# Sorting the experts of a two-layer MoE by row count: full units, shared units, and a reordered recurrence

## The chip, the core and the metric

The kernel runs on one NeuronCore of a Trainium2 chip, as one launch. Its engines have queues of their own and meet at semaphores: TensorE (PE, with its weight loads as PEld), VectorE (DVE), ScalarE (ACT), GpSimd (POOL) and SyncE (SP, which only issues transfers). The metric is the device time of one execution in microseconds (us); lower is better. Everything is float32.

## The reference, cut to what matters

Two layers of a hybrid block run over 256 latent tokens and 256 context tokens. Each layer mixes tokens in three branches (RWKV-7 recurrence, neighbourhood attention, mLSTM), and then applies a mixture of 64 experts, of which each token takes 8:

```python
eidx = lax.top_k(jnp.where(emask, sel, NEG_INF), TOP_K)[1]     # 8 of 64 experts
...
hg = jnp.einsum('td,edf->tef', hs, w_gate)
hu = jnp.einsum('td,edf->tef', hs, w_up)
routed = jnp.einsum('tef,efd->td', jax.nn.silu(hg) * hu * gates[:, :, None], w_down)
```

w_gate and w_up are 1024 x 128 for each expert, w_down is 128 x 1024. Layer 0 routes 512 tokens (4096 rows of expert work), layer 1 only the 256 latent ones (2048 rows). Evaluated on its inputs (seed 0), the reference gives these row counts: in layer 0 the fullest expert has 122 rows and 27 experts have more than 64; in layer 1 the fullest has 105 and 2 have more than 64.

The recurrence works on chunks of 64 tokens. Within a chunk and for each of two directions it inverts a triangular 64 x 64 matrix per head in six doubling levels, each of which needs the matrix masked for its level.

## The kernel before, in words

The program is a chain of stages with all engines meeting between them. Three of them are touched.

`stage_rwkv_scan` (L1038 and on) has 8 chunk steps in a layer, each for the two directions d. DVE masks the products M (L1189), ACT copies their parts to `sc_at` (L1110), DVE masks those six times (`levels`, L1196), and the doubling levels m = 0 to 5 go round PE (X, L1274), DVE (`correct`, L1202), PE (L1298, L1300) and ACT (L1125). Between the levels DVE prepares the next chunk (`cumulate` after m = 1, `operands` after m = 2 and 3).

`stage_dispatch` picks experts, ranks the rows of each expert, and GpSimd writes each token's number into a table `places` at row rank, column expert (L1609). PE computes the shared expert in the same stage. The largest count sets how many passes of 128 slots the next stage makes; it is 1 in both layers here.

`stage_experts` takes the 64 experts one after the other, in 8 loop bodies of 8 units. A unit is one expert with 128 slots:

- SP loads its 1.5 MB of weights into a ring of 4 (`xp_ring`, L1838), once the unit 4 before it has been multiplied.
- POOL gathers its token rows into a ring of 4 (`xp_xg`, L1871), and scatters its result rows (L1844). POOL's order is gather(u+4), scatter(u); a scatter first waits for the result rows in SBUF (`xp_out0`, `xp_out1`).
- PE transposes the rows (`turn`, L1917, 8 instructions), multiplies them with the two first weights (`gate_up`, L1925; the weights are the stationary side, 16 matmuls of 128 columns, which the trace shows as 32 instructions, two for each float32 matmul), and with the third (`down`, L1936, 4 instructions of 512 columns). Its order in unit u is turn(u+1), gate_up(u), down(u-1).
- ACT copies transposed rows out (L1956) and the sigmoid (L1962), DVE multiplies (L1989, L1991), and both copy the result rows out (L1968 and L1997).

`stage_combine` reads the result rows back (L2027).

Of the kernel before, what the change touches and what calls it, by code (L numbers as in the profile page):

```python
# [20 lines left out]
P = 128  # L21
D = 1024
# [21 lines left out]
SLOTS = 128  # L44
NO_TOKEN = 1 << 20
# [970 lines left out]
def stage_rwkv_scan(nc, k, l, pr, pn, sg, aa, kk, ka, y):  # L1016
# [11 lines left out]
    per_step = dict(gates=1, exps=1, feats=1, mats=1, turned=1, masked=1, parts=1, tok=1, cmask=2, x=6, xi=6, nn=5,  # L1028
# [4 lines left out]
    with ExitStack() as ctx:  # L1033
# [59 lines left out]
        with nc.Block(no_gpsimd_drain=True) as block:  # L1093

            @block.scalar
            def _(act):
                def exponentials(seg, i):
                    for d in range(2):
                        w(act, d, "gates", seg, i)
                        incl, excl, prime = (F, E, R) if d == 0 else (Z, R, E)  # L1100
                        act.activation(wl[i % 2][d][:], F[d][:, :, L - 1], ACT.Exp, scale=-DECAY)
                        act.activation(ex[d][:, 0], incl[d][:], ACT.Exp, scale=-DECAY)
                        act.activation(ex[d][:, 1], excl[d][:], ACT.Exp, scale=-DECAY)
                        act.activation(ex[d][:, 2], incl[d][:], ACT.Exp, scale=DECAY)
                        act.activation(ex[d][:, 3], prime[d][:], ACT.Exp, scale=-DECAY).then_inc(sem[d]["exps"].sem, 1)

                def step(seg, i):
# [5 lines left out]
                    for d in range(2):  # L1113

                        w(act, d, "turned", seg, i)
                        act.activation(bk[d][:, 0:HEADS:2], psBK[d][0], ACT.Copy)
                        act.activation(bk[d][:, 1:HEADS:2], psBK[d][1], ACT.Copy)
                        act.activation(uv[d][HD:P, 0:HEADS:2], psV[d][0][HD:P], ACT.Copy)
                        act.activation(uv[d][0:HD, 1:HEADS:2], psV[d][1][0:HD], ACT.Copy
                                       ).then_inc(sem[d]["tok"].sem, 1)  # L1120
                    for m in range(1, 6):
                        for d in range(2):
                            w(act, d, "nn", seg, i, m)
                            if m < 5:
                                act.activation(N[d][:], psN[d], ACT.Copy)  # L1125
                            act.activation(NT[d][:], psNT[d], ACT.Copy).then_inc(sem[d]["nout"].sem, 1)
                        if m == 1 and i + 1 < NCH:
                            exponentials(seg, i + 1)
# [9 lines left out]
                with act.Fori(0, 2) as seg:  # L1138
                    exponentials(seg, 0)
# [4 lines left out]
            def _(dve):  # L1144
# [40 lines left out]
                def step(seg, i):  # L1185
                    for d in range(2):
                        w(dve, d, "mats", seg, i)
                        for o in range(2):
# [3 lines left out]

                    def levels(d, first, end):
                        lev = k.cst(f"lev{d}").rearrange("p (m n) -> p m n", m=6)
# [3 lines left out]
                        return last  # L1198

                    def correct(d, m):  # L1200
                        w(dve, d, "x", seg, i, m + 1)
                        dve.tensor_tensor(N[d][:] if m == 0 else XI[d][:], psX[d], eye, ALU.add  # L1202
                                          ).then_inc(sem[d]["xi"].sem, 1)

                    for d in range(2):
                        w(dve, d, "parts", seg, i)
                        levels(d, 0, 1)
                        dve.drain()
                        dve.tensor_tensor(NT[d][:], cm[d][:, 0], eye, ALU.add).then_inc(sem[d]["cmask"].sem, 1)
                        if d == 0:  # L1210
                            levels(0, 1, 6).then_inc(sem[0]["cmask"].sem, 1)
                    correct(0, 0)
                    levels(1, 1, 6).then_inc(sem[1]["cmask"].sem, 1)
                    correct(1, 0)
                    for m in range(1, 6):
                        for d in range(2):
                            correct(d, m)
                        if i + 1 < NCH:

                            if m == 1:  # L1220
                                for d in range(2):
# [26 lines left out]
            def _(pe):  # L1248
# [6 lines left out]
                def step(seg, i):  # L1255
# [7 lines left out]
                    for m in range(6):  # L1263
                        for d in range(2):

                            if m == 0:
                                wp(d, "cmask", seg, i)
                            elif m > 1:
                                wp(d, "nout", seg, i, m - 1)
                            else:  # L1270
                                wp(d, "xi", seg, i, 1)
                                wp(d, "cmask", seg, i, 2)
                            for h, hp, r in heads:
                                last = pe.matmul(psX[d][r:r + HD, hp], cm[d][r:r + HD, m, hp],  # L1274
# [3 lines left out]
                        if m == 0:  # L1278
                            for d in range(2):
# [964 lines left out]
```

## Time and profile before

| | |
|---|---|
| median of 3 runs | 4053.21 us (4039.53 to 4056.08) |
| profiled execution | 4057.57 us, span 4055.5 us |
| PE busy in the span | 3009.0 us (74%) |
| VectorE, ScalarE, GpSimd busy | 1377.3, 920.1, 376.4 us |
| mean granted TensorE clock | 0.852 |
| HBM read | 458.53 MB |

The span runs from the first to the last instruction; the execution's own time is 2 us longer. A busy share is an average over stages with different limits, so a change in one stage is read from that stage: from what its engines wait for there.

### The profile page before, as it was taken

Reading aid. Unit: us, or ns where it says so; the run is one execution under the profiler, and the core shown is the slowest. Engines: PE = TensorE matmul, PEld = TensorE weight load, DVE = VectorE, ACT = ScalarE, POOL = GpSimd, SP = SyncE. Lnnn points to the kernel's source line nnn. Section 1 sums busy time; section 2 is a strip of 40 time slices with the busy share of each in tenths; the row PEclk is TensorE's granted clock in tenths of the full one; section 3 lists DMA queues with packets and bytes.
Section 4 is the critical chain, followed back from the end, with each engine's and each line's share of the span. In section 5 each row is a group of like instructions: output and inputs, shape, how many; then the busy total and the mean of one; then the engine's idle time right before and its main releaser. Section 6 shows DMA issues by size and latency. Waiting matters only on the chain. (4 is left out here: it accounts for less than half of the span.)

```text
span 4055.5 us, 59050 instructions
## 1 busy us (share of the span) xinstructions
PE 3009.0 (74%) x23346; PEld 2005.4 (49%) x23346; DVE 1377.3 (34%) x2939; ACT 920.1 (23%) x1990; POOL 376.4 (9%) x590
## 2 busy tenths in 40 slices
PE   3999765476749996699883999665476759679995
PEld 1444332265624443477772443322465637567774
DVE  1000855765641113111115001755756531211113
ACT  1001332433310002122221001324233300122221
POOL 0000000000000000433330000000000000233331
PEclk8999776687869997899996999766687879889997
DMA  5443000000012101478874311000000032167775
GB/s 235 196 187 149 18 11 11 11 3 3 2 78 109 64 19 56 156 286 309 290 275 196 124 62 62 11 0 22 2 3 3 2 151 97 50 243 271 274 253 207
DMA packets 78616, 456.54 MB, mean 113 GB/s; under 512 B 30896, under 2 KB 34352, under 8 KB 48720
## 3 DMA queue, kind: packets, MB, share of 16 engines
q1 hardware_dynamic: 39376, 403.17, 26.6%
q0 software_dynamic: 39040, 50.53, 3.6%
q8 instruction: 147, 2.41, 0.3%
q14 instruction: 53, 0.43, 0.0%
HBM read 458.53 MB, written 81.03 MB: 133 GB/s over the span
## 5 line engine op out<-in xcount | busy, mean ns | idle before, releaser
L1925 PE MATMUL xp_psG<-xp_xt,xp_ring 128*128 128x128 f32 x4096 | 503.9, 284 | 33.6 <-ACT xp_xt L1956 33.6
L1925 PEld LDWEIGHTS xp_psG<-xp_xt,xp_ring 128*128 128x128 f32 x4096 | 493.3, 200 | 44.5 <-ACT xp_xt L1956 36.9
L421 PE MATMUL win_ps<-h,win_ring 128*128 128x512 f32 x1024 | 449.2, 599 | 43.8 <-DMA win_ring<-in_win 43.8
L421 PEld LDWEIGHTS win_ps<-h,win_ring 128*128 128x128 f32 x1024 | 195.2, 192 | 288.8 <-issue 243.3
L1472 PE MATMUL mg_psG<-h,mg_ring 128*128 128x512 f32 (+1 forms) x768 | 264.2, 506 | 70.8 <-DMA mg_ring<-in_mg 40.1
L1936 PE MATMUL xp_psY<-xp_ring,xp_a 128*128 128x512 f32 x512 | 243.5, 598 | 17.6 <-DVE xp_y L1997 17.6
L1472 PEld LDWEIGHTS mg_psG<-h,mg_ring 128*128 128x128 f32 x768 | 151.3, 199 | 185.4 <-issue 134.7
L1989 DVE TENSOR_TENSOR xp_sg<-xp_sg,xp_psG 128x128 f32<-128x128 f32 x128 | 36.7, 287 | 586.3 <-ACT xp_sg L1962 586.3
L1460 POOL MEMSET scratch<- 128x1 f32 x2 | 0.2, 98 | 2338.8 <-POOLq L1352 2338.8
L1917 PE MATMUL xp_psT<-cst,xp_xg 128*128 128x128 f32 x1024 | 136.6, 280 | 85.2 <-DMA xp_xg<-h_rows,xp_ix 85.2
L1917 PEld LDWEIGHTS xp_psT<-cst,xp_xg 128*128 128x128 f32 x1024 | 120.9, 144 | 141.8 <-DMA xp_xg<-h_rows,xp_ix 101.2
L1298 PE MATMUL sc_ps<-sc_XI,sc_NT 64*64 64x64 f32 x2048 | 150.1, 243 | 51.0 <-DVE sc_XI L1202 50.7
L1300 PE MATMUL sc_ps<-sc_NT,sc_XI 64*64 64x64 f32 x2560 | 169.6, 236 | 2.1
L1956 ACT ACTIVATE xp_xt<-xp_psT 128x512 f32<-128x512 f32 x256 | 137.4, 598 | 145.2 <-PE xp_psT L1917 143.7
L1298 PEld LDWEIGHTS sc_ps<-sc_XI,sc_NT 64*64 64x64 f32 x2048 | 139.9, 152 | 55.8 <-issue 55.2
L1506 DVE TENSOR_TENSOR mg_gateb<-mg_gateb,mg_psY 128x512 f32<-128x512 f32 (+1 forms) x48 | 26.6, 554 | 397.7 <-PE mg_psY L1477 397.7
L1300 PEld LDWEIGHTS sc_ps<-sc_NT,sc_XI 64*64 64x64 f32 x2560 | 158.7, 151 | 3.9 <-issue 3.8
L1844 POOL DMA_INDIRECT y_rows<-xp_y,xp_dst x132 | 135.0, 1023 | 121.2 <-POOL xp_dst L1880 108.2
L1997 DVE COPY xp_y<-xp_psY 128x512 f32<-128x512 f32 x128 | 88.4, 691 | 166.1 <-PE xp_psY L1936 101.6
L1871 POOL DMA_INDIRECT xp_xg<-h_rows,xp_ix x128 | 132.6, 1036 | 109.5 <-POOL xp_ix L1866 104.9
L1936 PEld LDWEIGHTS xp_psY<-xp_ring,xp_a 128*128 128x128 f32 x512 | 87.9, 192 | 92.2 <-issue 92.2
L1968 ACT ACTIVATE xp_y<-xp_psY 128x512 f32<-128x512 f32 x128 | 76.5, 598 | 242.6 <-PE xp_psY L1936 176.2
(359 smaller groups left out, 4368.3 us busy)
## 6 DMA issues: line engine op xcount, KB each, us to landing
xp_ring<-in_moe SPq DMA_DIRECT2D x128, 1536.0 KB, 9.1
ada_ring<-in_ada SPq DMA_DIRECT2D x24, 2048.0 KB, 15.7
win_ring<-in_win SPq DMA_DIRECT2D x20, 2048.0 KB, 8.1
mg_ring<-in_mg SPq DMA_DIRECT2D x16, 2304.0 KB, 8.8
cb_yg<-y_rows SPq DMA_DIRECT2D x24, 1024.0 KB, 7.1
mg_wo<-in_wo SPq DMA_DIRECT2D x2, 4096.0 KB, 26.9
rt_sw<-in_moe SPq DMA_DIRECT2D x2, 3072.0 KB, 10.9
h_keep<-h SPq DMA_DIRECT2D x2, 2048.0 KB, 19.0
```

Of the source, the lines that this page charges most:

```text
L421: last = pe.matmul(ps[:, n % NB], ring[:, j % 2, c, m * P:(m + 1) * P], h[:, c], start=c == 0, stop=c == KD - 1)
L1298: pe.matmul(psN[d][r:r + HD, hp], NT[d][r:r + HD, hp], XI[d][r:r + HD, hp], start=True, stop=True)
L1300: last = pe.matmul(psNT[d][r:r + HD, hp], XI[d][r:r + HD, hp], NT[d][r:r + HD, hp], start=True, stop=True)
L1472: last = pe.matmul(psG[:, b, 0:N], ring[:, j, b * KD + c], h[:, c, t0:T], start=c == 0, stop=c == KD - 1)
L1844: pool.indirect_dma_start(k.d_y[0:N * TOP_K], bass.IndirectOffsetOnAxis(ap=dst[:, j:j + 1], axis=0), y[:, j], None, bounds_check=N * TOP_K ...
L1871: pool.indirect_dma_start(xg[:, u % 4], None, k.d_ht[0:N], bass.IndirectOffsetOnAxis(ap=ix[:, u % 4:u % 4 + 1], axis=0), bounds_check=N - ...
L1917: last = pe.transpose(psT[:, u % 2, c], xg[:, u % 4, c * P:(c + 1) * P], k.cst("ident"))
L1925: last = pe.matmul(psG[:, u % 2, q * SLOTS:(q + 1) * SLOTS], ring[:, u % 4, q * KD + c], xt[:, u % 2, c], start=c == 0, stop=c == KD - 1)
L1936: last = pe.matmul(psY[:, q], a[:, u % 2], wd[:, q * 512:(q + 1) * 512], start=True, stop=True)
L1956: last = act.activation(xt[:, u % 2, q * 4:q * 4 + 4], psT[:, u % 2, q * 4:q * 4 + 4], ACT.Copy)
L1968: act.activation(y[:, u % 2, 0:512], psY[:, 0], ACT.Copy).then_inc(out0.sem, 1)
L1997: dve.tensor_copy(y[:, u % 2, 512:D], psY[:, 1]).then_inc(out1.sem, 1)
```

## The change

Experts. The dispatch now ranks the experts by row count as well, writes the table by that rank (`pos`), and leaves the order of the experts in `perm`, from which SP reads the number of each expert before it issues the load (`value_load`). The fullest 40 (layer 0) or 16 (layer 1) get a unit each as before; the others share a unit in pairs, 64 slots each, on the lower and the upper 64 partitions of the output. That makes 52 units in layer 0 and 40 in layer 1, in 2 loop bodies of 26 and 20 units. If more experts have over 64 rows than there are full units, another pass is made. In `gate_up` and `down` the token rows are now the stationary side and the weights move (256 columns for gate and up together). The activations must be transposed for `down`, by one more PE instruction and a DVE copy (`flip`, `flipped_out`). The ring of weights has 8 slots, the ring of token rows has 2.

Recurrence. The first mask is taken from PSUM, masks 1 and 2 to 5 are single instructions over their levels, `cumulate` and `operands` are spread over m = 1 to 4, and the transposes of PE follow X of m = 1.

Dispatch. The matmul for the ranks and the transposes of places stand ahead of the shared expert on PE.

```diff
 # stage_experts
-        ring = sb("ring", [P, 4, 3 * KD, P])
+        ring = sb("ring", [P, RING, 3 * KD, P])
-        xg = sb("xg", [P, 4, D])
+        xg = sb("xg", [P, 2, D])
...
-                        sp.wait_ge(y_done.sem, n_at(r, i, u) + 1)
...
+                        for n, at in enumerate(places(i, u)):
+                            e = UNITS[u][2] + n
+
+                            sp.wait_ge(y_done.sem, n_at(r, i, user[e - RING]) + 1 + (UN if e >= RING else 0))
+                            which = sp.value_load(perm[0:1, bass.ds(at, 1)], min_val=0, max_val=E_ROUTED - 1)
...
                     def ahead(i, last):
                         for u in range(UN):
-                            if u + 4 < UN:
-                                gather(i, u + 4)
+                            if u + 2 < UN:
+                                gather(i, u + 2)
                             elif not last:
-                                gather(i + 1, u + 4 - UN)
+                                gather(i + 1, u + 2 - UN)
                             scatter(i, u)
...
-                        for q in range(2):
-                            for c in range(KD):
-                                last = pe.matmul(psG[:, u % 2, q * SLOTS:(q + 1) * SLOTS], ring[:, u % 4, q * KD + c],
-                                                 xt[:, u % 2, c], start=c == 0, stop=c == KD - 1)
+                        for c in range(KD):
+                            for at, m, slot in sides(u):
+                                last = pe.matmul(psG[at:at + m, u % 2, 0:2 * P].rearrange("p (q n) -> p q n", q=2),
+                                                 xt[:, u % 2, c, at:at + m], ring[:, slot, c:2 * KD:KD],
+                                                 start=c == 0, stop=c == KD - 1)
...
                     turn(0)
+                    turn(1)
                     for u in range(UN):
-                        if u + 1 < UN:
-                            turn(u + 1)
+                        if u:
+                            flip(u - 1)
                         gate_up(u)
                         if u:
                             down(u - 1)
+                        if u + 2 < UN:
+                            turn(u + 2)
+                    flip(UN - 1)
                     down(UN - 1)
...
 # stage_dispatch, vector
-                dve.tensor_scalar(plT[:], rank[:], float(NE), k.cst("ecol", NE), ALU.mult, ALU.add)
...
+                dve.tensor_scalar(gt[:], psC[0:NE, 0:NE], key[:], None, ALU.is_gt)
+                dve.drain()
+                dve.tensor_reduce(pos[:, 0:1], gt[:], AX.X, ALU.add)
...
+                dve.tensor_scalar(plT[:], rank[:], float(NE), pos[:, 1:2], ALU.mult, ALU.add)
...
 # stage_rwkv_scan, vector
-                        for m in range(first, end):
-                            last = dve.tensor_tensor(cm[d][:, m], at[d][:],
-                                                     lev[:, m].unsqueeze(1).broadcast_to([P, KC, L]), ALU.mult)
...
+                        return dve.tensor_tensor(cm[d][:, first:end],
+                                                 at[d][:].unsqueeze(1).broadcast_to([P, end - first, KC, L]),
+                                                 lev.unsqueeze(2).broadcast_to([P, end - first, KC, L]), ALU.mult)
...
-                            if m == 1:
-                                for d in range(2):
-                                    w(dve, d, "turned", seg, i)
-                                    cumulate(d, seg, i + 1)
-                            elif m in (2, 3):
-                                operands(m - 2, seg, i + 1)
+                            if m <= 2:
+                                w(dve, m - 1, "turned", seg, i)
+                                cumulate(m - 1, seg, i + 1)
+                            elif m <= 4:
+                                operands(m - 3, seg, i + 1)
```

Where the instructions stand is the same in every unit. TensorE before, from the gate_up of a unit in a body of layer 0 (`xp_g`, `xp_w`: rows and weights landed; `xp_xt`: transposed rows in SBUF; `xp_out0`, `xp_out1`: result rows copied out):

```order
L1925 MATMUL xp_psG<-xp_xt,xp_ring 128x128 [waits xp_xt_189]
L1925 MATMUL xp_psG<-xp_xt,xp_ring 128x128 x15
L1936 MATMUL xp_psY<-xp_ring,xp_a 128x512 [waits xp_out1_195,xp_out0_194,xp_act_192]
L1936 MATMUL xp_psY<-xp_ring,xp_a 128x512
L1917 MATMUL xp_psT<-cst,xp_xg 128x128 [waits xp_g3_180]
L1917 MATMUL xp_psT<-cst,xp_xg 128x128 x7
L1922 REGISTER_ALU [waits xp_w2_175]
```

TensorE in the changed kernel at the same place:

```order
L2023 MATMUL xp_psG<-cst,xp_a 128x128 [waits xp_act_197]
L2013 REGISTER_ALU [waits xp_w2_178]
L2016 MATMUL xp_psG<-xp_ring,xp_xt 128x256 [waits xp_xt_194]
L2016 MATMUL xp_psG<-xp_ring,xp_xt 128x256 x7
L2032 MATMUL xp_psY<-xp_ring,xp_aT 128x512 [waits xp_out1_202,xp_out0_201,xp_flip_out_199]
L2032 MATMUL xp_psY<-xp_ring,xp_aT 128x512
L2000 MATMUL xp_psT<-cst,xp_xg 128x128 [waits xp_g0_184]
L2000 MATMUL xp_psT<-cst,xp_xg 128x128 x7
```

Before, the eight transposes behind a down(u-1) are those of unit u+1; now they are those of unit u+2, and the flip stands ahead of gate_up.

GpSimd before, in a body: a gather of unit u+4, then the scatter of unit u.

```order
L1866 ISA [waits xp_turned_188]
L1866 COPY xp_ix<-xp_tok 128x1
L1871 DMA xp_xg<-h_rows,xp_ix 128x1024 [waits xp_ix_185]
L1877 REGISTER_ALU
L1880 ISA [waits xp_out0_194,xp_out1_195]
L1880 COPY xp_dst<-xp_tab 128x1
L1844 DMA y_rows<-xp_y,xp_dst 4096x1024 [waits xp_dst_186]
```

GpSimd in the changed kernel: a gather of unit u+2, the scatter of unit u, and the gather of unit u+3 behind it.

```order
L1949 COPY xp_ix<-xp_tok 128x1 [waits xp_turned_193]
L1953 DMA xp_xg<-h_rows,xp_ix 128x1024 [waits xp_ix_190]
L1962 COPY xp_dst<-xp_tab 128x1 [waits xp_out0_201,xp_out1_202]
L1927 DMA y_rows<-xp_y,xp_dst 4096x1024 [waits xp_dst_191]
L1947 REGISTER_ALU
L1949 COPY xp_ix<-xp_tok 128x1 [waits xp_turned_193]
L1953 DMA xp_xg<-h_rows,xp_ix 128x1024 [waits xp_ix_190]
```

The kinds and their alternation are the same; what moved is which unit a gather belongs to: two units ahead of the scatter, no longer four.

## Rows read from the trace of the kernel before

**Rows 1.** The page: busy us by engine.
```profile
PE 3009.0 (74%) x23346; PEld 2005.4 (49%) x23346; DVE 1377.3 (34%) x2939; ACT 920.1 (23%) x1990; POOL 376.4 (9%) x590
```
**Rows 2.** Windows, experts of layer 0 and 1: clock, DMA share, GB/s last.
```profile
1681.00:2125.00 444.00, 402.00 (x2731) 333.56 (x2732) 77.07 (x184) 120.15 (x248) 149.17 (x243) 0.96 0.80 284
3567.00:4016.00 449.00, 412.21 (x2816) 342.35 (x2816) 81.01 (x192) 124.05 (x256) 152.68 (x251) 0.96 0.71 247
```
**Rows 3.** One line's answers: first and last start of stage markers.
```profile
L1849 POOL MEMSET scratch<- x2: 98/98/98, 1655.6 to 3541.9; 128x1 f32 x2
L2027 SPq DMA_DIRECT2D cb_yg<-y_rows x24: 319/320/698, 2153.6 to 4036.3; - x24
...
4020.79 1.28 SPq L2027 DMA_DIRECT2D cb_yg<-y_rows  x3
```
**Rows 4.** Waits of PE in those two windows: us, times, longest.
```profile
PE xp_psT L1917 <- DMA xp_xg<-h_rows,xp_ix: 51.4, 12, 29.8
...
PE xp_psT L1917 <- DMA xp_xg<-h_rows,xp_ix: 30.4, 4, 26.2
```
**Rows 5.** Timeline of PE, one steady unit: start, duration, engine.
```profile
1871.92 1.04 PE L1917 MATMUL xp_psT<-cst,xp_xg 128*128 128x128 f32 x8
...
1872.80 3.74 PE L1925 MATMUL xp_psG<-xp_xt,xp_ring 128*128 128x128 f32 x32
...
1876.37 1.88 PE L1936 MATMUL xp_psY<-xp_ring,xp_a 128*128 128x512 f32 x4
...
1878.09 1.04 PE L1917 MATMUL xp_psT<-cst,xp_xg 128*128 128x128 f32 x8
```
**Rows 6.** Timeline, layer 1: from a down to the next gather.
```profile
3985.33 1.88 PE L1936 MATMUL xp_psY<-xp_ring,xp_a 128*128 128x512 f32 x4
...
3987.36 0.69 DVE L1997 COPY xp_y<-xp_psY 128x512 f32<-128x512 f32 x1 [0.87 <-PE xp_psY L1936]
...
3988.21 0.18 POOL L1880 COPY xp_dst<-xp_tab 128x1 uint32<-128x1 uint32 x1 [2.11 <-DVE xp_y L1997]
3989.28 1.03 POOL L1844 DMA_INDIRECT y_rows<-xp_y,xp_dst  x1 [0.88 <-POOL xp_dst L1880]
3990.31 0.20 POOL L1866 COPY xp_ix<-xp_tok 128x1 uint32<-128x1 uint32 x1
3991.36 1.03 POOL L1871 DMA_INDIRECT xp_xg<-h_rows,xp_ix  x1 [0.85 <-POOL xp_ix L1866]
```
**Rows 7.** First gather, who waits for it; landing of all 128 gathers.
```profile
1677.22 1.07 POOL L1871 DMA_INDIRECT xp_xg<-h_rows,xp_ix  x1 [0.93 <-POOL xp_ix L1866]
...
1681.25 1.97 PE L1917 MATMUL xp_psT<-cst,xp_xg 128*128 128x128 f32 x8 [29.75 <-DMA xp_xg<-h_rows,xp_ix]
...
DMA to landing us min/median/max: 3.2/7.6/14.5
```
**Rows 8.** Timeline of PE: three gate_up groups behind a gap.
```profile
1685.43 4.82 PE L1925 MATMUL xp_psG<-xp_xt,xp_ring 128*128 128x128 f32 x32
...
1725.23 5.37 PE L1925 MATMUL xp_psG<-xp_xt,xp_ring 128*128 128x128 f32 x32
...
3962.24 6.47 PE L1925 MATMUL xp_psG<-xp_xt,xp_ring 128*128 128x128 f32 x32 [4.43 <-ACT xp_xt L1956]
```
**Rows 9.** Timeline of PE in the recurrence: 64-column weights on alternating halves.
```profile
910.67 0.69 PE L1323 MATMUL sc_ps<-sc_uv,sc_bk 128*64 128x64 f32 x16
...
911.28 0.68 PE L1325 MATMUL sc_ps<-sc_ra,sc_S 64*64 64x64 f32 x16
```
**Rows 10.** L1894, the load of the table: landing.
```profile
DMA to landing us min/median/max: 11.4/11.4/11.5
```
**Rows 11.** Timeline of DVE in a recurrence step: corrections of the last two levels.
```profile
900.66 0.75 DVE L1202 TENSOR_TENSOR sc_XI<-sc_ps,cst 128x256 f32<-128x256 f32 x2
...
905.58 0.42 DVE L1202 TENSOR_TENSOR sc_XI<-sc_ps,cst 128x256 f32<-128x256 f32 x1 [1.20 <-PE sc_ps L1274]
```

More of the change, by code:

```diff
@@ L1138, in _ @@
                 with act.Fori(0, 2) as seg:
-                    exponentials(seg, 0)
+                    for d in range(2):
+                        exponentials(d, seg, 0)
                     for i in range(NCH):
@@ L1205, in step @@
                     for d in range(2):
+                        correct(d, 0)
                         w(dve, d, "parts", seg, i)
[L1207 to L1213, printed above, removed]
@@ L1569, in stage_dispatch @@
         cmax = sb("cmax", [1, 8])
+        key = sb("key", [NE, 1])
+        dg = sb("dg", [NE, NE])
+        gt = sb("gt", [NE, NE])
+        pos = sb("pos", [NE, 2])
+        eid = sb("eid", [NE, 1])
+        col_i = sb("coli", [NE, NE], U32)
+        col = sb("col", [NE, NE])
+        oh = sb("oh", [NE, NE])
+        over = sb("over", [NE, 4])
         ids = sb("ids", [P, NTT, TOP_K], U32)
@@ L1783, in stage_dispatch, with expert_units @@
                          KD, KD)):
             s.advance(n)
-def stage_experts(nc, k, l, t0, passes):
-    N = T - t0
-    UN = 8
-    NB = E_ROUTED // UN
-    names = ["xp_w0", "xp_w1", "xp_w2", "xp_w3", "xp_g0", "xp_g1", "xp_g2", "xp_g3", "xp_st0", "xp_st1", "xp_tab",
-             "xp_tok", "xp_ix", "xp_dst", "xp_waited", "xp_turned", "xp_xt", "xp_gu", "xp_sig", "xp_act", "xp_y", "xp_out0", "xp_out1", "xp_ready"]
+def expert_units(l):
+    heavy, pairs = HEAVY[l], (E_ROUTED - HEAVY[l]) // 2
+    hb, pb = heavy // BODIES, pairs // BODIES
+    units, e = [], 0
+    for u in range(hb + pb):
+        pair = (u + 1) * pb // (hb + pb) > u * pb // (hb + pb)
+        units.append((pair, sum(x[0] == pair for x in units), e))
+        e += 1 + pair
+    return heavy, pairs, hb, pb, units
@@ new lines, in stage_experts @@
+def stage_experts(nc, k, l, t0, passes, perm):
+    N = T - t0
+    NH, NP, HB, PB, UNITS = expert_units(l)
+    UN, NU, EB = HB + PB, NH + NP, HB + 2 * PB
+    RING = 8
+    user = [u for u, (pair, n, e) in enumerate(UNITS) for s in range(1 + pair)]
+    names = [f"xp_w{j}" for j in range(RING)] + [
+        "xp_g0", "xp_g1", "xp_st0", "xp_st1", "xp_tab", "xp_tok", "xp_ix", "xp_dst", "xp_waited", "xp_turned", "xp_xt",
+        "xp_gu", "xp_sig", "xp_act", "xp_flip", "xp_flip_out", "xp_y", "xp_out0", "xp_out1", "xp_ready"]
@@ L1826, in n_at, with column, places @@
             def n_at(r, i, u):
-                return r * E_ROUTED + i * UN + u
+                return r * NU + i * UN + u
+            def column(i, u):
+                pair, n, e = UNITS[u]
+                return bass.ds(NH + i * PB + n if pair else i * HB + n, 1)
+            def places(i, u):
+                pair, n, e = UNITS[u]
+                return [NH + s * NP + i * PB + n for s in range(2)] if pair else [i * HB + n]
             @block.sync
```

270 lines of the change are left out of this document (168 added, 102 removed).

## The prediction, made before the changed kernel ran

> **What bounds the kernel now.** I read the page's busy times first, then the expert stages in windows, then who waits in them, then one unit in order of time. PE is busy 74% of the span [rows 1], and in the two stretches of expert work it is busy 402 of 444 us and 412 of 449 us at a clock of 0.96, while the 16 DMA engines are busy 80% and 71% [rows 2]. So PE bounds the experts, and the transfers are not far behind. Its waits there are few: the gathered rows cost 51.4 us in layer 0, 29.8 of them before the first unit, and 30.4 in layer 1, 26.2 of them before the first [rows 4]. A steady unit is 6.17 us (1871.92 to 1878.09): 0.88 for eight transposes, 3.57 for gate_up, 1.72 for down, back to back [rows 5]. The stage runs from 1655.6 to 2153.6, 498 us, and from 3541.9 to 4020.8, 479 us [rows 3]. What matters about this unit is what it doesn't wait for: a gather is four units ahead of its use.
>
> **The order of the gather.** This is the step on which the forecast rests. GpSimd's program is gather(u+2), scatter(u), gather(u+3), scatter(u+1): the gather of unit u+2 stands behind the scatter of unit u-1, and that scatter waits until the result rows of u-1 have been copied out, so until down(u-1) is over. PE's program is gate_up(u), down(u-1), turn(u+2). So PE ends down(u-1), and the next thing in its queue wants rows whose gather can only be issued after that same down. Before, two whole units (12.3 us) lay between; now nothing does. Behind the waiting turn stand flip(u), gate_up(u+1) and down(u), and behind them everything else; there is no other work to put under the wait.
>
> Its length is read from the same pieces in the trace. down ends at 3987.21; VectorE's copy runs from 3987.36 to 3988.05; GpSimd copies the addresses at 3988.21, issues the scatter at 3989.28, copies the indices at 3990.31 and issues the gather at 3991.36 [rows 6]. That is 4.15 us. Then the rows must land. The least landing of 128 gathers is 3.2 us and the median 7.6, with weights streaming beside them; the first gather, with the weights mostly landed, is issued at 1677.22 and lets PE go at 1681.25, 4.0 us [rows 7]. In the changed loop, the weight loads also start when down ends. A full unit frees one slot, and I take 4.5 us of landing there; a shared unit frees two, and I take 5.8, the middle between 4.0 and 7.6. The bounds for both are 3.2 and 7.6. PE idles 8.6 or 9.9 us in each such unit.
>
> **What the gap does to the clock.** gate_up takes 3.6 to 3.7 us at full clock. After the gap at the start it took 4.82, after a gap of 3.2 us 5.37, after 4.43 us 6.47 [rows 8]. The granted clock fell to its lower level, 1.2 GHz, in or just behind each of these gaps and stayed there for 4 to 6 us of PE work, transposes included. A gap of 8.6 us is longer than two of the three that did this. I take 5.4 us at half speed, so 2.7 us lost in each unit; the bounds are 0 and the whole unit at the lower level.
>
> **PE's work in a unit.** A full unit: transposes 0.88, flip 0.11 (an eighth of them), gate_up 16 instructions of 256 columns. Down's four instructions of 512 columns take 0.43 each [rows 5], so 256 columns are 0.2145 and the 16 are 3.43; that is 0.14 less than now. Down stays 1.72, and 0.16 for the last one to drain: 6.3, with the clock 9.0 us. A shared unit has 32 and 8 instructions, but alternately on the two column halves. In the recurrence 16 such instructions of 64 columns on alternating halves take 0.61 us, 0.038 each [rows 9], where 64 columns of the down rows would be 0.054; so the halves do overlap, at least in part. I take full overlap with half a step of lead (3.6 and 2.1), 6.9 us, with the clock 9.6. Without overlap it would be 4.5 us more.
>
> TensorE: Matmul & The Clock Gate of the Trainium skill (Part 3, what overlaps and what doesn't) says that a weight load overlaps running matmuls only when it is for other rows of the array. Both halves use all 128 rows, so by that rule the loads of a shared unit would stand open. The recurrence's 128-row loads on alternating halves don't show this: they keep a pace of 0.038 us; the trace speaks against the rule.
>
> **The sum.** A stalled full unit is 9.0 + 4.15 + 4.5 = 17.6 us; a stalled shared one 9.6 + 4.15 + 5.8 = 19.5 us. Of the 26 units of a body in layer 0, 23 have the wait (u = 1 to 23), with 6 of 26 shared: 46 x 18.0 = 830 us. In layer 1 it is 17 of 20, 12 of 20 shared: 34 x 18.7 = 637 us. The three others of a body, with the last flip and down unhidden and a short wait at the join, I put at 27 us, so 54 for a layer. The start of a stage is 25.6 us now (1655.6 to 1681.25). The clearing of the gather ring is halved (-1.8 us), but eight loads are queued instead of four ahead of three table loads and the first gathers. The single table load landed in 11.4 us [rows 10]; I add 10 us net, bounds 0 and 20. The end, 7 us, stays. Layer 0: 36 + 830 + 54 + 7 = 927, against 498: +429. Layer 1: 36 + 637 + 54 + 7 = 734, against 479: +255.
>
> Removed work doesn't show: 36 units fewer, six bodies fewer per layer, 0.14 us less in a full gate_up are all inside this sum. DVE's new copy of the flipped activations and SP's loads from `perm` lie under gate_up and the wait; if that cover went, the copy would cost 0.3 us a unit. The ring of eight weights is never the late one: a full unit needs 1.5 MB in 17 us, and the mean in layer 0 now is 284 GB/s.
>
> **The recurrence.** VectorE's count of masks falls, its elements hardly do: five masks of one level become one of one and one of four. The first one is a pair of half-height instructions instead of one, at the same length. What moves is the end: now the corrections of level 4 come at 900.66, behind `operands`, and the last of level 5 ends at 906.0, five us on [rows 11]. In the change both `operands` are over before level 5, so one round of PE, DVE and ACT hides under them. I take 2.5 us in each of the 12 steps that prepare a next one (bounds -1 and 5): -30 us (+12 to -60).
>
> **Dispatch.** The ranks add some ten small VectorE operations and a PE round, but the places no longer wait for the first half of the shared expert, which itself starts later. These offset; 0, bounds -10 and +10 for both layers.
>
> Together: 4055.5 + 429 + 255 - 30 = 4709.5 us of span, 2 more for the execution's own time. The median of the runs shown lies 4 us under the profiled execution, so about 4707; I say 4700.
>
> **Rivals.**
> - The gap is short. If every gather lands in 3.2 us and PE keeps its clock, a unit is 6.3 + 4.15 + 3.2 = 13.6 us, 4.7 under my mean of 18.3; over 80 stalled units that is 376 us less, 4330. For it: less is in flight than before. Against it: the clock fell in all three gaps of [rows 8].
> - The gap is long. Landing at the 7.6 of the loaded case and a unit wholly at the lower clock (12.4): 24.1 us, 460 more, 5170. For it: loads start at the same moment as the chain, and SP and GpSimd compete. Against it: the engines would be busy only a third of the time.
> - The halves run in series: 36 x 4.5 = 160 us more, 4860.
> - Not slower, one mechanism: PE is not held by the gather at all, because the rows of u+2 are issued ahead of scatter(u-1) after all. It decides from 8.6 us of lead before turn(u+2). Then DMA bounds both stages: 444 x 0.80 = 355 us and 449 x 0.71 = 319 us of full DMA time [rows 2], more than PE's 335 and 266. With 36 and 7 at the ends the stages are 398 and 362: 217 less, and the recurrence 30: 3810 us. Against it stand the two programs as listed.
> - The change doesn't do what it says: more experts with over 64 rows than full units would make a second pass, and a stage would double, some 1500 us more, 6200. By the reference's counts (27 of 40, 2 of 16) it can't be.
>
> DMA: Bandwidth & Descriptors (Queues, rings and completion order) says that a DMA engine takes turns between its queues, a packet at a time. By this a gather under a pair of weight loads waits for packets in progress, which is a reason for the long case; no row separates this from plain sharing of bandwidth, and the sum uses the landing rows alone.
>
> **Chances.** My forecast 0.58; long gap 0.15; halves in series 0.12; short gap 0.10; not slower 0.03; second pass 0.02. The range 4440 to 5020 holds the forecast's own spread (landing and clock off by 3 us in a unit either way, 240 us), the serial halves and about a third of the short and the long case, 8 in 10 together. A measurement can tell 0.5% (20 us) from no change. Faster by more 0.03, within it 0.01, slower 0.96.
>
> **What will show it.** In the changed profile: PE's wait for `xp_xg` at the transposes, 80 times, about 8 to 10 us each, some 700 us in all, with the scatter's copy released by DVE's `xp_y` in between; the granted clock in the expert stages near 0.7; DMA share near a third to a half; the expert stages at 927 and 734 us. Instructions of the 64-column kind at about half their length in pace show the halves. I am wrong if PE's wait for `xp_xg` is under 100 us, or if the stages are shorter than 498 and 479 us.

## The result, and the profile after

The changed kernel takes 4829.24 us, median of 4 runs (4825.01 to 4838.67), against 4046.37 us for the kernel before on the same chip (4038.09 to 4056.08): ratio 1.194, 95% interval 1.190 to 1.198. The prediction was 4700 us in a range of 4440 to 5020. The profiled execution spans 4828.1 us, 772.6 more than before.

The page, busy us by engine, and the granted clock in 40 slices; it answers to [rows 1]:

```profile
PE 2954.2 (61%) x21112; PEld 1835.5 (38%) x21112; DVE 1371.3 (28%) x2885; ACT 843.1 (17%) x1846; POOL 287.7 (6%) x452
...
PEclk8997767886998766677666799766888887667666
```

The two stretches of expert work in windows, from the first transposes to the last (columns as in [rows 2]: PE, PEld, DVE, ACT, POOL busy, clock, DMA share, GB/s):

```profile
1669.00:2606.00 937.00, 427.36 (x1682) 303.78 (x1683) 76.67 (x198) 98.46 (x201) 121.01 (x198) 0.70 0.37 131
4035.00:4766.00 731.00, 330.83 (x1556) 212.05 (x1556) 57.98 (x150) 75.09 (x154) 91.71 (x150) 0.69 0.39 145
```

PE is busy 46% and 45% of them, the DMA engines 37% and 39%: neither is near its limit. The waits of PE in layer 0, and then in layer 1, name what it waits for (us, times, longest), against [rows 4]:

```profile
PE xp_psT L2000 <- DMA xp_xg<-h_rows,xp_ix: 536.5, 49, 32.7
...
PE xp_psT L2000 <- DMA xp_xg<-h_rows,xp_ix: 431.2, 39, 32.1
```

968 us in 88 places, where it was 82 us in 16. The timeline of one full unit, from transposes to transposes, shows the closed loop that the prediction described (the row of SPq issues the next weight load):

```profile
1698.64 1.97 PE L2000 MATMUL xp_psT<-cst,xp_xg 128*128 128x128 f32 x8 [10.34 <-DMA xp_xg<-h_rows,xp_ix]
...
1705.84 1.88 PE L2032 MATMUL xp_psY<-xp_ring,xp_aT 128*128 128x512 f32 x4
...
1708.55 0.33 SPq L1921 DMA_DIRECT2D xp_ring<-in_moe  x1
...
1708.60 0.18 POOL L1962 COPY xp_dst<-xp_tab 128x1 uint32<-128x1 uint32 x1 [15.02 <-DVE xp_y L2102]
1709.67 1.02 POOL L1927 DMA_INDIRECT y_rows<-xp_y,xp_dst  x1 [0.89 <-POOL xp_dst L1962]
1710.69 0.20 POOL L1949 COPY xp_ix<-xp_tok 128x1 uint32<-128x1 uint32 x1
1711.74 1.06 POOL L1953 DMA_INDIRECT xp_xg<-h_rows,xp_ix  x1 [0.85 <-POOL xp_ix L1949]
...
1717.74 1.97 PE L2000 MATMUL xp_psT<-cst,xp_xg 128*128 128x128 f32 x8 [10.02 <-DMA xp_xg<-h_rows,xp_ix]
```

down ends at 1707.72; GpSimd has sat idle for 15 us until VectorE's copy of its rows; the scatter goes first and the gather behind it, at 1711.74, 4.0 us after down. The rows land and PE goes on at 1717.74, 6.0 us later. The eight transposes take 1.97 us, where [rows 5] has 1.04: the granted clock is at its lower level, 1.2 GHz. Behind a shared unit the wait is longer, because two weight loads are issued at the end of its down; and at the end of layer 0, where no more weights are loaded, it is shorter:

```profile
1769.85 1.04 POOL L1953 DMA_INDIRECT xp_xg<-h_rows,xp_ix  x1 [0.85 <-POOL xp_ix L1949]
...
1778.77 1.97 PE L2000 MATMUL xp_psT<-cst,xp_xg 128*128 128x128 f32 x8 [13.09 <-DMA xp_xg<-h_rows,xp_ix]
...
2599.92 1.04 POOL L1953 DMA_INDIRECT xp_xg<-h_rows,xp_ix  x1 [0.85 <-POOL xp_ix L1949]
...
2604.11 1.97 PE L2000 MATMUL xp_psT<-cst,xp_xg 128*128 128x128 f32 x8 [8.32 <-DMA xp_xg<-h_rows,xp_ix]
```

So there are three landings in one stage: 8.9 us beside two loads, 6.0 beside one, 4.2 beside none.

The stage markers against [rows 3]:

```profile
L1932 POOL MEMSET scratch<- x2: 98/98/99, 1637.7 to 4003.8; 128x1 f32 x2
...
L2135 SPq DMA_DIRECT2D cb_yg<-y_rows x24: 319/319/648, 2635.8 to 4808.8; - x24
...
L2135 SPq DMA_DIRECT2D cb_yg<-y_rows x8: 319/326/631, 4793.5 to 4808.8; - x8
```

Layer 0 runs from 1637.7 to 2635.8, 998 us (498 before); layer 1 from 4003.8 to 4793.5, 790 us (479 before). That is 500 + 311 = 811 us more; everything else is 38 us shorter. Of the last part, the corrections of the recurrence, in layer 0 and then in layer 1, and the addresses of dispatch in both:

```profile
L1202 DVE TENSOR_TENSOR sc_XI<-sc_ps,cst x80: 411/424/426, 800.4 to 1115.5; 128x256 f32<-128x256 f32 x80
...
L1202 DVE TENSOR_TENSOR sc_XI<-sc_ps,cst x80: 411/424/426, 3376.0 to 3690.7; 128x256 f32<-128x256 f32 x80
...
L1794 DVE TENSOR_SCALAR rt_addr<-rt_last x2: 174/177/180, 1589.8 to 3977.0; 128x32 uint32<-128x32 f32 x1, 128x16 uint32<-128x16 f32 x1
```

The same in the kernel before:

```profile
L1202 DVE TENSOR_TENSOR sc_XI<-sc_ps,cst x80: 411/424/426, 800.6 to 1125.3; 128x256 f32<-128x256 f32 x80
...
L1202 DVE TENSOR_TENSOR sc_XI<-sc_ps,cst x80: 411/424/426, 2895.9 to 3220.1; 128x256 f32<-128x256 f32 x80
...
L1755 DVE TENSOR_SCALAR rt_addr<-rt_last x2: 151/154/158, 1609.6 to 3517.8; 128x32 uint32<-128x32 f32 x1, 128x16 uint32<-128x16 f32 x1
```

From the first correction to the last the recurrence takes 315.1 us instead of 324.7 in layer 0 and 314.7 instead of 324.2 in layer 1: 19 us less. From the last correction to the addresses it is 474.3 instead of 484.3 us, and 286.3 instead of 297.7: dispatch gives 21 us up to there, of which 5 go again between the addresses and the start of the expert stage (47.9 instead of 46.0 us, and 26.8 instead of 24.1).

### The profile page after: what moved, and what is told of

Read it like the earlier page. It is cut to its first block and busy times, and to the rows that moved or that the text cites. A ratio compares the mean times of both kernels' runs of the same rounds, so it can differ in the third digit from the quotient of the medians.

```text
span 4828.1 us, 54019 instructions
## 1 busy us (share of the span) xinstructions
PE 2954.2 (61%) x21112; PEld 1835.5 (38%) x21112; DVE 1371.3 (28%) x2885; ACT 843.1 (17%) x1846; POOL 287.7 (6%) x452
## 5 line engine op out<-in xcount | busy, mean ns | idle before, releaser
L2000 PE MATMUL xp_psT<-cst,xp_xg 128*128 128x128 f32 x736 | 176.6, 419 | 972.0 <-DMA xp_xg<-h_rows,xp_ix 967.6
L2016 PE MATMUL xp_psG<-xp_ring,xp_xt 128*64 128x256 f32 (+1 forms) x2048 | 438.1, 463 | 0.0
L2016 PEld LDWEIGHTS xp_psG<-xp_ring,xp_xt 128*64 128x64 f32 (+1 forms) x2048 | 314.1, 205 | 108.8 <-issue 45.0
L2097 DVE COPY xp_aT<-xp_psG 128x128 f32<-128x128 f32 x92 | 26.7, 290 | 992.4 <-PE xp_psG L2023 992.4
L2056 ACT ACTIVATE xp_xt<-xp_psT 128x512 f32<-128x512 f32 x184 | 99.9, 594 | 1111.4 <-PE xp_psT L2000 1111.4
L2032 PE MATMUL xp_psY<-xp_ring,xp_aT 128*64 128x512 f32 (+1 forms) x512 | 177.5, 603 | 3.6 <-DVE xp_aT L2097 3.6
L428 PE MATMUL win_ps<-win_ring,h 128*128 128x512 f32 x256 | 111.1, 594 | 0.0
L1927 POOL DMA_INDIRECT y_rows<-xp_y,xp_dst x96 | 97.9, 1020 | 83.8 <-POOL xp_dst L1962 78.5
L1288 PE MATMUL sc_ps<-sc_N,pr 64*64 64x64 f32 x1280 | 62.2, 242 | 64.1 <-DVE pr L1193 38.2
L1953 POOL DMA_INDIRECT xp_xg<-h_rows,xp_ix x92 | 96.0, 1043 | 78.8 <-POOL xp_ix L1949 76.8
## 6 DMA issues: line engine op xcount, KB each, us to landing
mg_wo<-in_wo SPq DMA_DIRECT2D x2, 4096.0 KB, 26.8
```

The costliest lines, as they stand in the source:

```text
L428: last = pe.matmul(ps[:, n % NB], h[:, c, m * P:(m + 1) * P], ring[:, j % 2, c], start=c == 0, stop=c == KD - 1)
L1288: last = pe.matmul((psX if m else psR)[d][r:r + HD, hp], cm[d][r:r + HD, m, hp], N[d][r:r + HD, hp] if m else k.cst("eye")[r:r + HD], star ...
L1927: pool.indirect_dma_start(k.d_y[0:N * TOP_K], bass.IndirectOffsetOnAxis(ap=dst[:, j:j + 1], axis=0), y[:, j], None, bounds_check=N * TOP_K ...
L1953: pool.indirect_dma_start(xg[:, u % 2], None, k.d_ht[0:N], bass.IndirectOffsetOnAxis(ap=ix[:, u % 2:u % 2 + 1], axis=0), bounds_check=N - ...
L2000: last = pe.transpose(psT[:, u % 2, c], xg[:, u % 2, c * P:(c + 1) * P], k.cst("ident"))
L2016: last = pe.matmul(psG[at:at + m, u % 2, 0:2 * P].rearrange("p (q n) -> p q n", q=2), xt[:, u % 2, c, at:at + m], ring[:, slot, c:2 * KD:K ...
```

## The experiments

Ratios are to the kernel before, measured on the same chip.

### One place earlier

```diff
-                            if u + 2 < UN:
-                                gather(i, u + 2)
+                            if u + 3 < UN:
+                                gather(i, u + 3)
```
(and three gathers ahead of the loop)

> The changed kernel with one thing moved: GpSimd issues each gather one place earlier, so gather(u+2) stands ahead of scatter(u-1) instead of behind it (three gathers before the first scatter instead of two). The two buffers for gathered rows, the units, the column halves, the eight weight buffers and every other engine stay. Theory (the wait for the late gather is the whole loss of the expert stages): gather(u+2) then only waits for turn(u), which lies two units before its use, about 12 us at 6.3 us a unit; the chain of 4 us is gone from the path and a landing of 6 to 8 us fits. PE's wait for xp_xg falls from 968 us to under 150, the stages come down to what the transfers allow, about 417 us (31.6 start, 355 DMA, 30 end) and 380 us (31, 319, 30) instead of 998 and 790: 4829 - 991 = 3840 us, 3780 to 3920. Rival 1 (two buffers are too few, whatever the order): landings reach 15 us under full load, so waits of some us remain in most units, 4000 to 4300 us. Rival 2 (the moving weights, the column halves or the flip cost more than they save and the wait only covered it): not under 4046 us even with the wait gone.

Measured: 4075.4 us, ratio 1.0055 (1.0036 to 1.0074). 754 of the 783 us come back with a change of the order in GpSimd's program alone. The number I expected, 3840, was missed, and the expectation holds the reason: it gave the gather two units of lead. PE's order is gate_up(u), down(u-1), turn(u+2), and gather(u+2) now stands behind scatter(u-2), so behind down(u-2): the lead is one unit. Less the chain of 4 us, that is under the landing. PE's waits in this run:

```profile
PE xp_psT L2000 <- DMA xp_xg<-h_rows,xp_ix: 295.3, 61, 32.8
```

Without the two starts it is about 230 us, 4 us each, and the clock still falls (0.83 from 1700 to 2000). The time alone would also fit rival 1, two buffers too few (4000 to 4300 us); the run with gathers two places earlier has the same two buffers and decides against it.

### The old kernel with the late gather

```diff
-                            if u + 4 < UN:
-                                gather(i, u + 4)
+                            if u + 2 < UN:
+                                gather(i, u + 2)
```
(and two gathers ahead of the loop)

> The kernel before with only the depth of its gathers changed: gather(u+2) instead of gather(u+4) is issued ahead of scatter(u), so it stands behind scatter(u-1) as in the changed kernel. Its four row buffers, four weight buffers, 64 whole units a layer and resident activations as the moving operand stay. Theory: the order alone makes the wait. A unit becomes 6.2 us of work + 4.0 us from down to the gather + 6 us of landing + 1.7 us for the clock = 17.9 us, 11.7 more; 64 units in each of two layers, less the first ones: about 124 x 11.7 = 1450 us more, 5500 us (5300 to 5700), clock near 0.7 in the stages. Rival (the wait needs what else the change brings: weight loads in pairs, a ring of eight, column halves): it stays within 100 us of 4046.

Measured: 5028.47 us, ratio 1.242 (1.240 to 1.244). The rival is dead: with four row buffers, four weight buffers and no shared unit the wait is there (895 us of PE idle in 111 places, clock 0.76). The size was overrated, 979 us instead of 1450, because a body of the old kernel has only eight units, and around the joins of bodies the waits are short or absent (4.2, 5.7 and 0 us at 1906.52, 1913.89 and 1919.94): of every eight intervals two take 6 to 7 us on average, and the other six 15 to 21. So a unit took 14.9 us on average (first to last transposes of layer 0, 1672.6 to 2611.0, over 63) and not 17.9.

### The recurrence alone

The edit is the whole recurrence of the changed kernel, put into the kernel before.

> The kernel before with only the recurrence of the changed one (fewer, wider masks and the new order of operands, exponentials and turned rows); dispatch and experts as before. In the trace of the changed kernel everything outside the expert stages is 38 us shorter. Theory: all of that is the recurrence, 2.4 us in each of 16 steps: 4046 - 38 = 4008 us, ratio 0.991. Rival 1: my predicted 30 us (12 steps of 2.5): 4016. Rival 2: it comes from dispatch, which starts the shared expert later but no longer waits for its first half: no more than 10 us here, 4036 or above.

Measured: 4025.75 us, ratio 0.9945 (0.9931 to 0.9958), so 22 us less, 17 to 28. Rival 2 is out; the theory (38) and my predicted 30 are both too large. It agrees with the 19 us that the trace shows for the recurrence; most of the other half of the 38 us is dispatch, by the two traces.

### Work in the gap

```diff
                         if u + 2 < UN:
+                            for n in range(18):
+                                pe.matmul(psT[:, u % 2, 0:4].rearrange("p c n -> p (c n)"), xt[:, u % 2, 0],
+                                          xt[:, u % 2, 0:4].rearrange("p c n -> p (c n)"), start=True, stop=True)
                             turn(u + 2)
```

> The changed kernel with work put into PE's gap, to part the clock's share from the wait itself: between down(u-1) and turn(u+2) PE runs 18 more matmuls of 512 columns whose result is never used (written to the token tile that turn(u+2) overwrites). At 0.43 us each they fill 7.7 of the 10 to 11 us of the gap, and none should end after the rows have landed. Theory: the work behind the gap runs at half speed now and costs 1.7 us in each of 88 waits (a full unit takes 7.95 us from its transposes to its down, and 6.3 at full clock); with the clock kept, 100 to 150 us go: 4680 to 4730 us, and eight transposes take 0.9 us instead of 1.97. Rival 1: the 2 to 3 us that stay idle are enough to lower the clock again: no change, 4830. Rival 2: the fillers delay the transposes (they run at half speed themselves, 15 us): up to 5 us a unit more, 5200 us.

Measured: 5059.54 us, ratio 1.249 (1.247 to 1.251). Each unused matmul is two instructions, so the 18 took twice what I had reckoned and were longer than the gap: rival 2, though at full clock. It shows what a unit costs without cold work:

```profile
1804.97 1.04 PE L2000 MATMUL xp_psT<-cst,xp_xg 128*128 128x128 f32 x8
1805.84 0.27 PE L2023 MATMUL xp_psG<-cst,xp_a 128*128 128x128 f32 x1
1805.95 3.62 PE L2016 MATMUL xp_psG<-xp_ring,xp_xt 128*128 128x256 f32 x16
1809.41 1.88 PE L2032 MATMUL xp_psY<-xp_ring,xp_aT 128*128 128x512 f32 x4
1811.12 15.61 PE L2046 MATMUL xp_psT<-xp_xt 128*128 128x512 f32 x36
...
1826.57 1.04 PE L2000 MATMUL xp_psT<-cst,xp_xg 128*128 128x128 f32 x8
```

From the first transpose to the end of down (1804.97 to 1811.29) it is 6.32 us. The same stretch in the changed kernel (1698.64 to 1707.72, in the rows above) takes 9.08; the 7.95 of the expectation was counted from 1699.77, the sixth of the eight transposes. Over all 80 units of the long wait it is 8.5 us where the gate_up is a full one and 8.8 where it is a shared one in the changed kernel, and 6.4 and 6.6 here: the clock costs 2.1 us a unit. Half of the unused matmuls (in the next expectation too, 6.15 and 7.9 are to be read as 6.3 and 9.1):

> The changed kernel with half as many unused matmuls in the gap as in the run before it: 9 of 512 columns between down(u-1) and turn(u+2). The 18 took 15.6 us (each is two instructions of 0.43 us) and were the longer part themselves; what they did show is the unit's work at full clock, 6.15 us from the transposes to the end of down against 7.9 in the changed kernel. 9 take 7.7 us and leave 2 to 3 us idle. Theory (clock and wait are separate costs): units lose 1.8 us less each, 88 x 1.8 = 158 less: 4670 us, 4650 to 4730. Rival (an idle stretch of 2 to 3 us lowers the clock as one of 10 does): 4830, transposes at 1.97 us as before.

Measured: 4757.71 us, ratio 1.175 (1.171 to 1.179): 71 us less than the changed kernel, half of what I expected. The gaps that were left are 2.4 us behind most full units, and there the clock was kept in some and lost in others; behind shared ones they are mostly about 5 us, and it was lost in nearly all:

```profile
1800.14 1.79 PE L2000 MATMUL xp_psT<-cst,xp_xg 128*128 128x128 f32 x8 [2.37 <-DMA xp_xg<-h_rows,xp_ix]
...
1818.32 1.10 PE L2000 MATMUL xp_psT<-cst,xp_xg 128*128 128x128 f32 x8 [2.41 <-DMA xp_xg<-h_rows,xp_ix]
...
1835.22 1.09 PE L2000 MATMUL xp_psT<-cst,xp_xg 128*128 128x128 f32 x8 [2.45 <-DMA xp_xg<-h_rows,xp_ix]
```

The first unit, behind cold transposes, took 18.2 us and the next 16.9. Over the 80 units the work takes 7.6 and 7.7 us, so 0.9 and 1.1 us of the 2.1 came back in each, 79 us, where the run gained 71. So clock and wait are separate costs, and an estimate of the clock's share of the 783 us is 80 x 2.1 = 170; the rest is mainly the wait itself.

### Small weight loads

```diff
-                            sp.dma_start(ring[:, e % RING], k.d_moe[l, bass.ds(which, 1)].rearrange(
+                            sp.dma_start(ring[:, e % RING, 0:1], k.d_moe[l, bass.ds(which, 1), :, 0:P].rearrange(
```

> The changed kernel with 1 of the 24 column blocks of each expert's weights loaded (64 KB instead of 1.5 MB; the rest of the ring is set to zero once before the stage, some 22 us in each layer by the 1.83 us for a twelfth of it), so the gathers run beside nearly no other transfer; PE's and GpSimd's work and order stay. Theory (the 6.2 us of median landing are half the transfers beside it): landing falls to 3.5 to 4, each of 88 waits to about 8 us: 4829 - 88 x 2.4 + 44 = 4660 us, 4620 to 4720. Rival 1 (the landing is the gather's own time, whatever runs beside it): 4829 + 44 = 4873. Rival 2 (PE also waits for weights somewhere): under 4600.

The kernel leaves out 23 of the 24 blocks, so its results are not the layer's and only its time counts. Measured: 4606.08 us, ratio 1.138 (1.134 to 1.141), so 223 us less than the changed kernel; I expected 169. The landing of all 92 gathers:

```profile
DMA to landing us min/median/max: 3.2/4.2/4.8
```

It was 3.3/6.2/15.0 in the changed kernel. All gathers now land as the last ones of layer 0 do there. Over the 80 long waits, 30 of them behind shared units and 50 behind full ones, the landings sum to 321 us instead of 545. That is 224 us of the 234 that the stages save behind their first transposes. The clearing of the ring took 20.6 us in each layer, but the start of a stage grew by only 5 (36.4 and 36.3 us instead of 31.5 and 31.3): the loads of the table, issued behind the weight loads, now land in 2.0 us and not in 11.4 to 12.3. Rival 1 is dead. Rival 2 put its line at 4600 and the run came within 6 us of it, but what it saved is accounted for without a wait for weights.

### The halves one after the other

```diff
-                        for c in range(KD):
-                            for at, m, slot in sides(u):
+                        for at, m, slot in sides(u):
+                            for c in range(KD):
```
(and the same in down)

> The changed kernel with the two experts of a shared unit one after the other on PE instead of alternately: in gate_up all eight chunks of the first half of the columns and then the eight of the second, in down the same. The same 40 instructions. Theory (alternation is what makes the halves run beside each other): 32 instructions of 256 columns take 6.9 us instead of 3.6 and 8 of 512 take 3.4 instead of 1.9, 4.8 us in each of 36 shared units, all of it on the path since PE starves in each: 4829 + 173 = 5000 us, 4960 to 5050. Rival (the halves overlap in either order, or in neither): 4829.

Measured: 4916.34 us, ratio 1.214 (1.211 to 1.218): 87 us more than the changed kernel, 2.4 in each of 36 shared units, half of what I expected. A shared gate_up and a shared down of this run:

```profile
1897.18 7.98 PE L2016 MATMUL xp_psG<-xp_ring,xp_xt 128*64 128x256 f32 x32
...
1923.66 1.94 PE L2032 MATMUL xp_psY<-xp_ring,xp_aT 128*64 128x512 f32 x8
...
2147.40 6.31 PE L2016 MATMUL xp_psG<-xp_ring,xp_xt 128*64 128x256 f32 x32
```

Over all 36 shared units gate_up takes 7.2 us on average where the alternating one takes 4.8, and 2.4 us in each of 36 are the 87, so alternation does make the halves overlap there. The 7.98 us hold some cold work; without it the 32 instructions take 6.31 (the last row), where the alternating ones take 3.67 (in a run below). That isn't quite no overlap: a step of 256 columns is 0.2145 us, so 32 of them with the end would be about 7.1 us, and 6.31 is about 28 of them. In the trace the last four instructions of the first half and the first four of the second take 0.92 us together, four steps instead of eight. down takes 1.94 in either order: its halves are four instructions each, and they overlapped although the four of one stand ahead of the four of the other. That was 1.5 of the 4.8 us that I expected.

### Two places earlier

```diff
-                            if u + 2 < UN:
-                                gather(i, u + 2)
+                            if u + 4 < UN:
+                                gather(i, u + 4)
```
(and four gathers ahead of the loop)

> The changed kernel with each gather issued two places earlier: GpSimd's order is gather(u+4), scatter(u), with four gathers before the first scatter; still two row buffers, so gather(u+4) waits for turn(u+2). With one place earlier the run gave 4075 us and PE still waited 240 us in 59 places beside the two starts: there gather(u+2) stands behind scatter(u-2), so its lead is one unit less the 4 us chain, not two units as I had written. Now it stands ahead of scatter(u-2), and only turn(u) releases it. Theory (order is all, and two buffers are enough): lead about 12 us minus 1, over the median landing of 7.5; waits under 60 us beside the starts, the clock near full in the stages, which end by the transfers at about 417 and 380 us: 3840 us, 3800 to 3900, so faster than the kernel before by 4 to 6%. Rival 1 (two buffers are too few under full load): landings of 12 to 15 us come often, 3900 to 4000 us. Rival 2 (what is left is the weights and not the gathers): no better than 4060.

Measured: 3883.78 us, ratio 0.960 (0.957 to 0.963). This version beats both kernels, by 167 and 945 us. Its waits in layer 0 and in layer 1, and windows of both stages behind the start:

```profile
PE xp_psT L2000 <- DMA xp_xg<-h_rows,xp_ix: 81.7, 17, 32.8
...
PE xp_psT L2000 <- DMA xp_xg<-h_rows,xp_ix: 79.5, 17, 32.2
```
```profile
1660.00:2054.00 394.00, 336.97 (x1667) 237.16 (x1666) 76.01 (x197) 97.75 (x200) 119.99 (x196) 0.93 0.83 309
...
3484.00:3807.00 323.00, 271.87 (x1543) 174.09 (x1544) 57.28 (x149) 74.43 (x152) 90.49 (x148) 0.90 0.85 327
```

The clock is back at 0.93 and 0.90, and the transfers run at 309 and 327 GB/s where the old kernel had 284 and 247. The stages take 457 us (1626.9 to 2084.0) and 384 (3452.3 to 3836.1). I expected 417 and 380; 3884 lies in the range that I gave. Landings are slower than in the runs above, median 9.8 us.

### Four row buffers

```diff
-        xg = sb("xg", [P, 2, D])
+        xg = sb("xg", [P, 4, D])
```
(with four semaphores and index columns, and 48 full units in layer 0)

> The kernel with gathers two places ahead (3884 us, 0.960 of the kernel before), now with four row buffers instead of two, so gather(u+4) waits only for turn(u). So that the four buffers divide a body, layer 0 has 48 full units and 8 shared ones (56 units, not 52); layer 1 keeps its 40 units and is the clean comparison. There the stage takes 384 us (3452.4 to 3836.1), with 45 us of waits for rows beside the start and the 16 DMA engines busy 85%. Theory (the transfers now bound the stages: landings grew to a median of 9.8 us under the load, and a wait for rows stands for a wait for bytes): layer 1 stays at 375 to 390 us, layer 0 gets no shorter either, in all 3884, 3860 to 3910. Rival (two buffers are the limit left): the 45 us go in layer 1, stage 335 to 345, and about 35 in layer 0: 3800 us.

Measured: 3885.34 us, ratio 0.9585 (0.952 to 0.965), the same as with two buffers. Layer 1, the clean comparison, takes 377 us (3473.0 to 3849.8) instead of 384, and PE's waits beside the start are 39 us instead of 47. The 323 us from the first transposes on, which are here at 3506 and in the run above at 3484, show the transfers at the same rate as there:

```profile
3506.00:3829.00 323.00, 276.38 (x1590) 177.94 (x1591) 58.89 (x153) 76.32 (x156) 89.17 (x146) 0.91 0.85 329
```

The rival asked for 335 to 345 us, so two buffers are not what limits. That the bytes do is argued and not shown: the DMA engines are busy 85% of this stretch and PE 86%, landings have slowed to a median of 11.1 us, and no run had both the early gathers and fewer bytes.

## Why the prediction was right, and where its sizes were off

**The mechanism** stands: the order of GpSimd's program against that of PE. Moving the gather two places, with nothing else changed, took 945 us off, and putting the late gather into the old kernel added 979.

**The chain** from down to the gather: predicted 4.15, measured 4.1 us on average (4.0 in the unit shown).

**The landing** is the term that was mis-sized. I took 4.5 and 5.8 us; it is 5.9 behind full units and 8.8 behind shared ones (medians of the 50 and the 30 long waits; the bounds were 3.2 and 7.6, so the second lies outside). The 4.5 leaned on the first gather of the stage (4.0, [rows 7]), which had most of the weights behind it; the changed kernel's own unloaded landing is 4.2. A weight load is issued right behind the end of down, 3 us before the gather (at 1708.55, the gather at 1711.74), and behind a shared unit a second one 1.2 us later.

**The clock**: predicted 2.7 us a unit, measured 2.1 on average (2.8 in the unit shown). The transposes and part of gate_up are cold, as in [rows 8], on average some 4.2 us of work and not 5.4.

**PE's work**: 6.3 predicted for a full unit at full clock, 6.4 measured; for a shared one 6.9 predicted and 6.6 measured. The halves overlap fully, 3.67 us for 32 instructions in the run with gathers two places ahead, beside 3.62 for 16:

```profile
1903.14 3.67 PE L2016 MATMUL xp_psG<-xp_ring,xp_xt 128*64 128x256 f32 x32
...
1909.55 3.62 PE L2016 MATMUL xp_psG<-xp_ring,xp_xt 128*128 128x256 f32 x16
```

The Trainium skill's rule weighed there (TensorE: Matmul & The Clock Gate, Part 3, what overlaps and what doesn't) is that a weight load overlaps matmuls only for other rows of the array. Here loads for all 128 rows on alternating column halves cost nothing that these rows can show, so the measurement decides against it for this case. The full units' loads, of all rows and all columns, don't show either, so what hides a load here isn't the change of halves alone.

**The units**: the 46 stalled intervals of layer 0 (turn 3 to 25 of each body: 1681.57 to 2130.82 and 2167.61 to 2604.11) take 885.8 us, 19.26 each, against 18.0; the 34 of layer 1 take 679.1, 19.97 against 18.7. That is +56 and +42 us. By terms, over the 80 intervals: from the issue of the gather to the first transpose 549 us instead of 399 (50 x 4.5 + 30 x 5.8), +150; the work with its clock 688 instead of 738, -50; the chain 328 instead of 332, -4; the other 2 are rounding. So a landing taken too short was in part made good by a clock loss taken too long, and that the total came within 3% is partly luck.

**Start, join and end**: I gave 61 us a layer to the units without the wait and the end. The first two intervals take 12.3, the join of the bodies 36.8 (2130.82 to 2167.61) and the tail from the last transposes 31.7 us, 81 in layer 0 and 79 in layer 1: +38 together. The start took 31.6 and 31.3 us where I had 36: -9.

**The recurrence** gave 19 us, not 30: 1.6 us in each of 12 steps instead of 2.5. **Dispatch** gave most of the other 19 (17 by the rows above), not 0. The places no longer wait for the shared expert's first half, and what I set against that (later start of the shared expert) cost at most the 5 us behind the addresses. That this is the reason is argued from the program; no run tried dispatch alone.

Together: 56 + 42 + 38 - 9 + 11 - 19 = 119 us on the predicted span of 4709.5, which is the 4828.1 measured. All the waits named were seen: the 80 long ones take 877 us where I said 700, and of the other 91 us in eight places 65 are before the first units. The clock was 0.70 and 0.69, the DMA share 0.37 and 0.39.

**The rivals.** "Not slower" was worked out at 3810 us for a gather that runs early enough. The run that does this took 3884. The total is 2% off, but the stages are 457 and 384 us where the rival had 398 and 362, so they gain 136 us and not 217; full DMA time is not what they reach (0.83 and 0.85 busy). The long case had the better landing (7.6, against 6.9 on average over the 80) and the wrong clock. The halves in series cost 87 us, not 160, when forced.

## What to carry to other kernels

Where one in-order queue issues both the fetch for unit u+2 and the store of unit u-1, write down for each fetch which result it stands behind, and count the lead from there to its use, in units of the consumer's own order. The number of buffers doesn't give that lead: with four, the old kernel with the late gather still waited 895 us. Here one place was worth 754 us and the second 192, and two more buffers nothing. Give a transfer's landing the value that it has beside what starts at the same event, not the best one in the trace.

## What the runs showed of the hardware

- The same gather of rows lands in 4.2 us beside loads of 64 KB (maximum 4.8 in 92), 5.9 beside one load of 1.5 MB, 8.8 beside two, and 9.8 at 83 to 85% DMA share (medians).
- The small loads of the table land in 11.4 to 12.3 us behind eight weight loads of 1.5 MB, and in 2.0 when these are 64 KB.
- An idle stretch of 2.4 us of PE was followed by transposes at the lower clock in some units (1.79 us) and by fast ones in others (1.10 us) of the same run.
- Matmuls on separate column halves with 64 resident columns overlap fully when they alternate (3.67 us for 32 instructions, 3.62 for 16 with all columns). One half behind the other, the last four instructions of the first overlap with the first four of the second: all of a down (two groups of four, 1.94 us), but only that much of a gate_up (two groups of 16, 6.31 us).
